# Down weights in one run a partition, gate and up columns in pairs, and x2 summed on TensorE

### Which function is being tuned?

```python
x = x + h @ w_out[l]                      # x2, 256 tokens x 1024
xn = rms_norm(x, norm_ffn_g[l])
x = x + hier_moe(xn, ...)

def chunk_fn(args):                       # inside hier_moe
    tc, cc = args                         # tokens, gates (T x 32, two non-zero a token)
    h = jax.nn.silu(jnp.einsum('td,edh->teh', tc, w_gate)) * jnp.einsum('td,edh->teh', tc, w_up)
    h = h * cc[..., None].astype(h.dtype)
    return jnp.einsum('teh,ehd->td', h, w_down)
# w_gate, w_up: 32 x 1024 x 512, w_down: 32 x 512 x 1024, all float32
```

### What does the change do?

The down weights are read as four neighbouring rows a partition, one run of 16 KB, so that hidden feature 4p + 2h + k lies on partition p. To match this, `gate_up` takes the gate and up columns in pairs: column block h holds columns 4n + 2h + q with q = 0, 1. TensorE adds x2 into the `acc` banks by eight products with the identity, two behind each of the experts 3 to 6. At the end nothing is added any more: VectorE copies two blocks of the sum and SyncE stores them, ScalarE copies the two others and stores them itself. One copy far ahead uses another semaphore.

```diff
--- before.py
+++ after.py
@@ -96,7 +96,7 @@
 
         sem_names = (
             "consts consts2 w_first gain vecs vecs2 lora_w lora2 biasc xre "
-            "rms0 xsn vecT gmixT gmix PT xT xnT xhi xlo xmix "
+            "rms0 xsn vecT gmixT gmix xT xnT xhi xlo xmix "
             "hi lo_d half projev "
             "vecmm vec vecst hank lora lt sgm loraout gout "
             "sq ssum qks qkn vtT vtok score nmx prob pnorm pT pTc av avc "
@@ -105,7 +105,7 @@
             "lnm lnsq lnv lnsd yr ysplit ylo "
             "hm hhi hlo r2s x2 x2T x2Tc r2 r2q rn wr wrg logit rt iota cum cumd gates gsel2 sel gmat xp ovf found foundT "
             "xd xe_a xe_d gu sil h hTp hTs wTp wTs dn ysb comb osel oxd oxe "
-            "fin och out ch_d ch_p"
+            "fin fin_a och out ch_d ch_p"
         ).split()
         s = {n: ctx.enter_context(nc.semaphore("s_" + n)) for n in sem_names}
         pre_in = [ctx.enter_context(nc.semaphore(f"s_pre{i}")) for i in range(2)]
@@ -338,9 +338,11 @@
 
         wg_v = w_gate[0].rearrange("e (p k) n -> e p (k n)", p=P)
         wu_v = w_up[0].rearrange("e (p k) n -> e p (k n)", p=P)
-        wd_v = w_down[0].rearrange("e (h p k) n -> e p h (k n)", h=2, k=2)
+        wd_v = w_down[0].rearrange("e (p k) n -> e p (k n)", p=P)
 
         rows = R(O_K, P, p1=NVEC)
+
+        out_v = out[0].rearrange("(a p) d -> p a d", p=P)
 
         block = ctx.enter_context(nc.Block())
 
@@ -387,14 +389,9 @@
                 view = (wg_v, wu_v, wd_v)[q]
                 if isinstance(e, int):
                     src = view[e]
-                elif q < 2:
+                else:
                     src = view[bass.ds(e, 1)].rearrange("o p n -> (o p) n")
-                else:
-                    src = view[bass.ds(e, 1)].rearrange("o p h n -> (o p) h n")
-                dst = slot_of(idx)
-                if q == 2:
-                    dst = dst.rearrange("p (h n) -> p h n", h=2)
-                sp.dma_start(dst, src).then_inc(slot_in[ORDER[idx % NR]], 16)
+                sp.dma_start(slot_of(idx), src).then_inc(slot_in[ORDER[idx % NR]], 16)
 
             sp.wait_ge(s["y"], 1)
             def load(idx):
@@ -427,10 +424,10 @@
                     sp.wait_ge(s["dn"], NE + i)
                     for q in range(3):
                         moe_load(q, e, q)
-            for j in range(4):
+            for j in range(2):
                 cols = slice(256 * j, 256 * j + 256)
                 sp.wait_ge(s["fin"], j + 1)
-                sp.dma_start(out[0].rearrange("(a p) d -> p a d", p=P)[:, :, cols], xrs[:, :, cols]).then_inc(s["out"], 16)
+                sp.dma_start(out_v[:, :, cols], xrs[:, :, cols]).then_inc(s["out"], 16)
             sp.wait_ge(s["out"], 64)
 
         @block.gpsimd
@@ -784,6 +781,13 @@
                     silu(NE + i, 0)
                     h_turned(NE + i, 0)
 
+            act.wait_ge(s["comb"], NE + n_over)
+            for i in range(2):
+                cols = slice(512 + 256 * i, 768 + 256 * i)
+                act.activation(xrs[:, :, cols], acc[2 + i][:, :].rearrange("p (a n) -> p a n", a=TT), ACT.Copy).then_inc(s["fin_a"], 1)
+                act.wait_ge(s["fin_a"], i + 1)
+                act.dma_start(out_v[:, :, cols], xrs[:, :, cols]).then_inc(s["out"], 16)
+
         @block.vector
         def _(dve):
             chain = [0]
@@ -830,7 +834,7 @@
             pre_lo(dve, 1)
             pre_lo(dve, 2)
             dve.wait_ge(s["vecT"], 1)
-            flink(dve.tensor_copy(VT, banks[1][:, 0:NVEC]), "PT", 1)
+            link(dve.tensor_copy(VT, banks[1][:, 0:NVEC]))
             dve.wait_ge(s["vecmm"], 1)
             dve.tensor_tensor(TAB, banks[0][0:H, 0:NV], R(O_G + 384, NV, p1=H), ALU.add).then_inc(s["vec"], 1)
             dve.wait_ge(s["bt"], 2)
@@ -1344,9 +1348,8 @@
                     rows_out(n, 0)
 
             dve.wait_ge(s["comb"], NE + n_over)
-            for j in range(4):
-                v = xrs[:, :, 256 * j:256 * j + 256]
-                dve.tensor_tensor(v, v, acc[j][:, :].rearrange("p (a n) -> p a n", a=TT), ALU.add).then_inc(s["fin"], 1)
+            for j in (0, 1):
+                dve.tensor_copy(xrs[:, :, 256 * j:256 * j + 256], acc[j][:, :].rearrange("p (a n) -> p a n", a=TT)).then_inc(s["fin"], 1)
 
         @block.tensor
         def _(pe):
@@ -1844,10 +1847,9 @@
             def gate_up(b, xt, wg, wu):
                 for k in range(KD):
                     for j in range(4):
-                        w = (wg, wu)[j // 2].rearrange("p (k n) -> p k n", k=KD)
-                        ins = pe.matmul(gu_bank[b][32 * j:32 * j + 32, 0:256], xt[k],
-                                        w[:, k, 256 * (j % 2):256 * (j % 2) + 256], start=(k == 0), stop=(k == KD - 1),
-                                        skip_group_check=True)
+                        w = (wg, wu)[j // 2].rearrange("p (k n h q) -> p k h n q", k=KD, h=2, q=2)
+                        ins = pe.matmul(gu_bank[b][32 * j:32 * j + 32, 0:256], xt[k], w[:, k, j % 2],
+                                        start=(k == 0), stop=(k == KD - 1), skip_group_check=True)
                 ins.then_inc(s["gu"], 1)
 
             def turn_weights(b):
@@ -1937,6 +1939,10 @@
             leave(2)
             for e in range(3, 7):
                 step(e)
+                for a in range(TT):
+                    c0 = 256 * (e - 3)
+                    pe.matmul(acc[e - 3][:, 256 * a:256 * a + 256], ident, xrs[:, a, c0:c0 + 256], start=False, stop=True,
+                              skip_group_check=True)
             pe.wait_ge(s["found"], 1)
             q0 = slice(S, S + MAXP)
             found = SC(1828, 4)[q0]
```

### What did one profiled run look like?

The page is one execution under the profiler, slowest core; times in us unless marked ns, Lnnn a source line. Parts: engine busy times, 40 slices in busy tenths (PEclk is TensorE's granted clock), DMA queues, the critical chain, the costliest instruction groups (busy, mean ns, idle before and its releaser), DMA issues.

```text
span 772.6 us, 16051 instructions
## 1 busy us (share of the span) xinstructions
PE 606.3 (78%) x7336; PEld 464.9 (60%) x7336; DVE 263.1 (34%) x492; ACT 179.1 (23%) x304; POOL 35.5 (5%) x61
## 2 busy tenths in 40 slices
PE   2988699899999999999876677586578766657665
PEld 2976698788889999876543344353345444324433
DVE  4690986785439483442310001010001000000101
ACT  5332764434336344411000001000000000000000
POOL 3000000000000400000000000000000000000000
PEclk9999799999999999899989779788878988887888
DMA  9866361030293878799999999999999999999993
GB/s 292 233 103 185 110 211 63 4 111 3 67 372 109 283 245 321 305 386 423 426 427 423 423 429 421 423 428 425 422 428 425 423 424 425 425 427 425 425 422 117
DMA packets 38105, 240.22 MB, mean 311 GB/s; under 512 B 2796, under 2 KB 8132, under 8 KB 21652
## 3 DMA queue, kind: packets, MB, share of 16 engines
q1 hardware_dynamic: 34328, 233.62, 74.2%
q10 hardware_dynamic: 2732, 4.22, 3.0%
q0 software_dynamic: 976, 1.33, 0.7%
HBM read 236.54 MB, written 2.62 MB: 310 GB/s over the span
## 4 chain that ended last, share of the span: by engine, by line
PE 43%; DMA 37%; DVE 8%; issue 5%; SPq 4%; ACT 2%; DVEq 0%
DMA ring<-in_w_up_dram 21%; PE bank L1367 17%; DMA ring<-in_w_gate_dram 11%; PE bank L1848 10%; DMA ring<-in_w_in_dram 5%; PE bank L1874 3%; SPq L397 3%; PE bank L1840 2%; PE bank L1883 2%; DVE ring L842 1%; PE bank L1815 1%; DVE wl L295 1%; PE bank L1585 1%; DVE ring L1028 1%; PE bank L1428 1%
## 5 line engine op out<-in xcount | busy, mean ns | idle before, releaser
L1848 PE MATMUL bank<-ring,reg 128*32 128x256 f32 x1248 | 133.1, 496 | 65.4 <-issue 29.0
L1848 PEld LDWEIGHTS bank<-ring,reg 128*32 128x32 f32 x1248 | 69.8, 141 | 106.3 <-issue 97.5
L1367 PE MATMUL bank<-xs,wh 128*128 128x256 f32 x640 | 120.4, 290 | 3.6 <-DVE xs L817 3.6
L1257 DVE TENSOR_TENSOR slab<-bank,reg 64x256 f32<-64x256 f32 x32 | 13.7, 428 | 282.0 <-ACT reg L756 282.0
L1367 PEld LDWEIGHTS bank<-xs,wh 128*128 128x128 f32 x640 | 102.4, 196 | 5.8 <-issue 5.5
L1367 PE MATMUL bank<-xs,wl 128*128 128x256 f32 x320 | 91.8, 287 | 0.0
L1848 PE MATMUL bank<-slab,reg 128*32 128x256 f32 x576 | 58.6, 484 | 32.0 <-DMA slab<-in_w_up_dram 14.3
L756 ACT ACTIVATE reg<-bank 64x256 f32<-64x256 f32 x32 | 12.0, 376 | 293.5 <-PE bank L1848 293.5
L295 DVE TENSOR_TENSOR wl<-ring,wh 128x2048 fp32r<-128x2048 f32 x28 | 63.8, 2288 | 25.1 <-ACT wh L290 24.6
L1367 PEld LDWEIGHTS bank<-xs,wl 128*128 128x128 f32 x320 | 62.7, 196 | 0.0
L290 ACT ACTIVATE wh<-ring 128x2048 fp32r<-128x2048 f32 x28 | 53.6, 1914 | 39.0 <-DMA ring<-in_w_in_dram 26.4
(11 more groups left out here) (326 smaller groups left out, 845.9 us busy)
## 6 DMA issues: line engine op xcount, KB each, us to landing
ring<-in_w_up_dram SPq DMA_DIRECT2D x20, 2048.0 KB, 38.8
ring<-in_w_down_dram SPq DMA_DIRECT2D x20, 2048.0 KB, 41.5
ring<-in_w_gate_dram SPq DMA_DIRECT2D x19, 2048.0 KB, 42.4
ring<-in_w_in_dram SPq DMA_DIRECT2D x9, 2048.0 KB, 10.0
slab<-in_w_up_dram SPq DMA_DIRECT2D x9, 2048.0 KB, 38.7
slab<-in_w_down_dram SPq DMA_DIRECT2D x9, 2048.0 KB, 41.8
slab<-in_w_gate_dram SPq DMA_DIRECT2D x9, 2048.0 KB, 41.5
reg<-in_w_gate_dram SPq DMA_DIRECT2D x4, 2048.0 KB, 43.2
```

What stands on the lines that cost most here:

```text
L1257: dve.tensor_tensor(hb, gu_bank[b][64:128, 0:256], sg, ALU.mult).then_inc(s["h"], 1)
L1367: ins = pe.matmul(bank_ap, stat[a], mov[b], start=(first and i == 0 and fresh), stop=(last and i == 2), skip_group_check=True)
L1848: ins = pe.matmul(gu_bank[b][32 * j:32 * j + 32, 0:256], xt[k], w[:, k, 256 * (j % 2):256 * (j % 2) + 256], start=(k == 0), stop=(k == KD ...
```

### How long did it take before?

| | before |
|---|---|
| median of 3 runs | 775.65 us (771.96 to 775.76) |
| the profiled execution: its own time | 774.41 us |
| the profiled execution: its span | 772.6 us |
| TensorE busy (matmul) | 606.3 us, 78% of the span |
| VectorE, ScalarE, GpSimd busy | 263.1, 179.1, 35.5 us |
| moved by DMA | 240.22 MB in 38105 packets, mean 311 GB/s |
| share of the chain that ended last | PE 43%, DMA 37%, DVE 8% |
| granted TensorE clock, mean | 0.904 |

### What was expected?

The prediction took the weight stream to bound the kernel where the change acts. From 775.65 us it subtracted 0.7 for the end and about 1 for packets, giving 774.0 us, within 0.5% of before, range 769.5 to 777.5.

### Faster or slower?

The kernel needs nearly the same time, 0.27% less.

The kernel after takes 771.38 us (median of 20 runs, 769.6 to 774.47) against 774.02 us before (20 runs, 771.4 to 775.76). The ratio is 0.9973, 95% interval 0.9961 to 0.9985: 2.6 us faster by the medians and 2.1 by the ratio, small, but clear of the spread. The profiled execution has a span of 769.6 us where before had 772.6.

What follows compares the result with a forecast made beforehand.

Steps and rivals of the forecast that it cites:

- The kernel is bound by its weight stream there: From 380 us on, DMA engines at a share of 1.01 and about 425 GB/s, TensorE busy some 55 of 80 us.
- I see no sign that the short runs cost anything: Down loads: 8 KB runs cost nothing visible; issue to landing 41.8 us, against gate 42.4 and up 39.1 with long runs.
- about 1 us booked for packets, under 3 at most: Whole weight stream: fewer packets from 16 KB down runs save less than about 1 us in the sum, under 3 if any.
- The end saves 0.7 us: After the last product: VectorE's half issued by about 768.6 us, ScalarE's by about 769.2, against 769.95; 0.7 us saved.
- Reading the gate and up columns in pairs keeps the products' length: Gate and up products on TensorE: multiplies should keep their length; mid-kernel losses fall into 4 us of idle time.
- The case that was feared, reads at half the rate: Gate and up products: paired reads halve their rate, giving about 815 us; slower by over 0.5% had chance 0.09.
- The products that add x2 are absorbed: Experts 3 to 6: eight added products, about 0.4 us each, vanish before the first weight waits of 3.79 and 4.59 us.

### Why was the prediction right in its direction and roughly in its size, and where its steps missed?

The main cause of the gain is the number of DMA packets. The weight stream, from the first refill of a weight slot to the last expert's gate and up products, got 1.99 us shorter (424.90 us in place of 426.89, means of the profiled kernels), because a down load is 128 packets of 16 KB instead of 256 of 8 KB and all 16 DMA engines are busy throughout. With the layout of the weights changed alone the kernel took 771.06 us against 773.92, ratio 0.9961 (0.9946 to 0.9977), which is the whole gain; with 8 KB packets from neighbouring memory the stream was back at 426.91 us, and with 4 KB packets it was 430.85 us. The prediction gave 774.0 us, between 769.5 and 777.5, and within 0.5% of before. The measured 771.38 us lies inside, 0.3% below the 774.02 us of before.

The prediction subtracted 1.7 us from 775.65 us, the median of three runs of the kernel before; over 20 runs that median is 774.02. So 1.6 of the 2.6 us by which 774.0 lies too high come from its base. The change that it forecast was a gain of 1.7 us, and the measured one is 2.6.

- *The kernel is bound by its weight stream there.* Right: the DMA share is 1.01 in all the kernels, and the time moved with the stream.
- *"I see no sign that the short runs cost anything"; about 1 us booked for packets, under 3 at most.* This term was mis-sized: it is 2.0 us, and it is nearly all of the effect. The sign was looked for in the wrong row, the time from issue to landing of a down load (41.8 us) beside that of a gate load (42.4). In a full queue that time is not what a load costs, as loads lie ahead of it: 2 MB in 41.8 us would be 50 GB/s, and the engines moved 425 GB/s. With fewer packets it rose, to 43.4 us for down and 44.6 for gate, while the stream got shorter. The rate of the stream tells the cost, 425 GB/s with 8 KB down packets and 427 with 16 KB; alone, as it stood for the kernel before, it was no proof either way.
- *The end saves 0.7 us, by two copies and two stores on each of two engines.* This step failed. The last output issue does end 0.9 us sooner, counted from the last product's end (at 766.28 from 763.84 in place of 769.95 from 766.61), but the end of the span came only 0.1 us sooner: 5.93 us behind that product on average over the four kernels with the new end (5.76, 5.87, 5.94, 6.14), 6.07 over the two with the old one (5.99, 6.15). With the new end alone the kernel took 773.09 us, ratio 0.9993 (0.998 to 1.0006). The step priced the issues and left out what they start: 1 MB of output. In each of the six kernels the stores need some 3.2 us of all 16 DMA engines. With the new end a store takes 3.5 us from issue to landing on SyncE's queue, where it had been 2.7, and the engines are all but full until the last byte. With the old one they were not full between the stores, as the two lines below show. The stores are done 4.7 to 4.9 us behind the last product with the new end and 5.1 to 5.3 with the old, some 0.4 us sooner. Of this most is lost again between the stores and the end of the span, 1.0 to 1.2 us in place of 0.9; why, the traces do not show.

Two stretches of the kernel before, whose last product ends at 766.61 us (columns: stretch, its length, busy time of PE, PEld, DVE, ACT and POOL, granted clock, DMA share, GB/s):

```profile
768.00:769.00 1.00, 0.00 (x0) 0.00 (x0) 1.00 (x2) 0.00 (x0) 0.00 (x0) 1.00 0.70 237
769.00:770.00 1.00, 0.00 (x0) 0.00 (x0) 0.11 (x1) 0.00 (x0) 0.00 (x0) 1.00 0.66 215
```

The timeline behind the last product in the kernel after, then the stretches of the kernel with the new end alone, whose last product ends at 768.33 us:

```profile
763.86 1.29 DVE L1352 COPY reg<-bank 128x512 f32<-128x512 f32 x2 [1.27 <-PE bank L1885]
764.49 0.44 ACTq L789 DMA_DIRECT2D out_dram<-reg  x1
764.58 1.70 SPq L430 DMA_DIRECT2D out_dram<-reg  x2
764.97 0.60 ACT L787 ACTIVATE reg<-bank 128x512 f32<-128x512 f32 x1 [0.52 <-ACT reg L787]
765.60 0.64 ACTq L789 DMA_DIRECT2D out_dram<-reg  x1
```

```profile
769.00:770.00 1.00, 0.00 (x0) 0.00 (x0) 0.65 (x2) 0.52 (x1) 0.00 (x0) 1.00 0.08 24
770.00:771.00 1.00, 0.00 (x0) 0.00 (x0) 0.00 (x0) 0.07 (x1) 0.00 (x0) 1.00 1.02 333
771.00:772.00 1.00, 0.00 (x0) 0.00 (x0) 0.00 (x0) 0.00 (x0) 0.00 (x0) 0.86 1.03 334
772.00:773.00 1.00, 0.00 (x0) 0.00 (x0) 0.00 (x0) 0.00 (x0) 0.00 (x0) 0.50 1.04 346
```

From 770 to 773 us the engines are full at some 340 GB/s. At that rate 1.05 MB are 3.1 us, and no faster copy or issue shortens them. A store that begins sooner might; no run tried it.

- *Reading the gate and up columns in pairs keeps the products' length.* Nearly: at a granted clock of 1.00 a product's median went from 379 to 388 ns and a gate and up block from 3.59 to 3.76 us, alike in the three kernels with paired reads. This 0.17 us shows for the first expert, whose block the first refill waits for (3.89 us from the block's start to that issue in place of 3.72), and in the last one; between them the block lies in the shadow of the stream. The case that was feared, reads at half the rate, did not occur.

The Trainium skill ("SBUF — State Buffer", "Specifications (TRN2)", the row on cachelines) has it that full bandwidth needs at least two hits in a 16-byte line. The pairs of float32 are such a case, and this trace agrees only nearly: the block is 5% longer, and the measurement decides.

- *The products that add x2 are absorbed.* Right. In the kernel after they take some 1.1 us in each of experts 3 to 6. Counted from the first refill, TensorE comes to its first wait for weights, ahead of expert 7, at 66.8 us in place of 64.3, but the wait is 1.03 us in place of 3.79, so that expert 7 starts at 67.8 us and had started at 68.1. The stream had 424.79 us with these products and 425.01 without. The second wait, ahead of expert 8, did not shrink; it grew from 4.59 to 6.75 us. Expert 7 was done in 8.05 us where it had taken 10.29, as its granted clock was 1.00 in place of 0.76, but expert 8's weights landed no sooner than the stream brought them.

The prediction came out well in part since two errors offset each other: 1 us too little for the stream, 0.6 too much for the end. Stream and end together, some 2.1 us, are the 2.1 us that the ratio of 0.9973 stands for; the 0.5 us more between the medians lie within its interval. Of the 3.0 us between the two profiled spans, 1.66 lie ahead of the stream, where the six profiled kernels show no effect of the change; they come mostly from TensorE's clock, 0.50 against 0.85 in the stretch of 312 to 316 us.

### What carries over to other kernels?

Where every DMA engine is busy all the time, count the packets: in this kernel each cost its engine a fixed time beside its bytes, 8.9 ns between 4 and 16 KB, and a layout that lets a partition's data be one run is worth an estimated (packets saved / 16) times that, even if the runs were 8 KB long already. It is a small gain, 0.5% of the stream here. Take a transfer's cost from the rate of the stream, never from the time between issue and landing in a full queue. At the end of a kernel price the bytes of the output first: copies and issues that are made faster gain nothing more once the stores themselves fill the engines.

### What did the runs show of the hardware?

A packet's fixed time was 8.9 ns from 16 to 8 KB (1.99 us for 224 more packets an engine) and 8.8 ns from 8 to 4 KB (3.96 us for 448). The Trainium skill ("DMA: Bandwidth & Descriptors", the note to the table under "Measured (HBM→SBUF, 128 partitions, SWDGE, issued from GpSimd)") tells of about 10.5 ns a packet at the floor of a 4 KB transfer, whose packets are far smaller. This case has the same order at 8 KB, inside a full stream that SyncE issues, where it is 0.5% of the stream's time.

How long SyncE's issues take went with the packets too. From 460 to 700 us a weight load's issue took 0.33 us in the median and at most 1.4 with down loads of 128 packets, 3.9 to 4.2 us in the median and at most 9.7 with 256. With 512 packets the issues of gate loads took 8.3 to 14.1 us and most others 1.2, as in this row of SyncE's queue in the kernel with four 4 KB runs a partition:

```profile
475.02 14.12 SPq L399 DMA_DIRECT2D ring<-in_w_gate_dram  x1
```

The time from issue to landing of an up load fell there to 31.0 us, from 38.9 with two runs of 8 KB and the same end. It cost nothing here beyond the packets' own time, as the DMA share stayed at 1.01. That a queue holds only so many packets, and the issue waits for room, would explain it; it was not tested by itself, and neither was whether such issues would cost time on an engine that has other work.
